# Single-precision products issued as left and right halves of the weights' columns

**Profiler page.** One profiled execution on the slowest core, in us unless ns is written; L12 is line 12 of the kernel. 1 busy time (PEld: TensorE's weight loads), 2 busy tenths in 40 slices (PEclk: granted clock), 3 DMA queues, 4 the chain that ended last, 5 costly groups with the idle time before them and its releaser, 6 DMA issues. The chain is left out here.

```text
span 3504.3 us, 72647 instructions
## 1 busy us (share of the span) xinstructions
PE 3308.1 (94%) x32106; PEld 2068.6 (59%) x32106; DVE 1858.6 (53%) x2564; ACT 1415.1 (40%) x2038; POOL 435.6 (12%) x302
## 2 busy tenths in 40 slices
PE   7998999999899898999998899999999999999999
PEld 3444767664444344998997456656644566657544
DVE  4665565664344733566664546655443366754442
ACT  3553454533365531333333435553322255533321
POOL 3000000002000001333432032300000132200000
PEclk9998999999899999999999999999999999999999
DMA  5102110104234643111111121001022211020211
GB/s 174 36 25 58 43 30 24 42 24 133 84 72 112 141 120 108 67 67 46 67 67 72 40 78 42 25 28 54 10 87 67 61 42 42 1 65 25 64 66 49
DMA packets 308337, 215.34 MB, mean 61 GB/s; under 512 B 125411, under 2 KB 283950, under 8 KB 305454
## 3 DMA queue, kind: packets, MB, share of 16 engines
q1 hardware_dynamic: 307608, 210.70, 20.1%
q10 hardware_dynamic: 442, 0.37, 0.0%
HBM read 173.26 MB, written 41.98 MB: 61 GB/s over the span
## 5 line engine op out<-in xcount | busy, mean ns | idle before, releaser
L142 PE MATMUL psum<-u,w_hi 128*128 128x512 f16 x2368 | 713.7, 384 | 38.9 <-ACT X L735 13.1
L142 PE MATMUL psum<-u,w_lo 128*128 128x512 f16 x1184 | 453.7, 383 | 0.0
L142 PEld LDWEIGHTS psum<-u,w_hi 128*128 128x128 f16 x2368 | 233.1, 99 | 328.3 <-issue 29.7
L1005 PE MATMUL psum<-w_hi,merged 128*128 128x512 f16 x768 | 233.7, 383 | 13.2 <-PEq L1712 7.3
L2557 DVE CUSTOM_DVE_ANT_0 probs_att<-psum,bias_att 128x1024 f32<-128x1024 f32 x128 | 156.8, 1225 | 165.2 <-PE psum L2352 164.7
L115 DVE SCALAR_TENSOR_TENSOR w_lo<-stage,w_hi 128x1024 f16<-128x1024 f32 x140 | 170.7, 1240 | 129.6 <-ACT w_hi L109 129.1
L2330 PE MATMUL psum<-u,w_hi 128*128 128x512 f16 x768 | 231.7, 384 | 6.7 <-PEq L1043 6.7
L1005 PE MATMUL psum<-held_hi_out,merged 128*128 128x512 f16 x768 | 231.3, 380 | 0.0
L142 PEld LDWEIGHTS psum<-u,w_lo 128*128 128x128 f16 x1184 | 116.8, 99 | 143.0 <-issue 5.7
L97 POOL TENSOR_TENSOR w_hi<-stage,w_scale 128x1024 f16<-128x1024 f32 x36 | 69.1, 1920 | 954.7 <-PE psum L2330 847.6
L175 PE MATMUL psum<-w_hi,u 128*128 128x128 f16 x2048 | 173.2, 220 | 0.0
(11 more groups left out here) (447 smaller groups left out, 6867.4 us busy)
## 6 DMA issues: line engine op xcount, KB each, us to landing
stage<-w_in SPq DMA_DIRECT2D x72, 512.0 KB, 5.0
X<-rwkv_chunks SPq DMA_DIRECT2D x14, 1792.0 KB, 7.6
stage<-ab_w_in SPq DMA_DIRECT2D x48, 512.0 KB, 4.9
stage<-rw_w_in SPq DMA_DIRECT2D x32, 512.0 KB, 4.3
rwkv_chunks<-work_rp SPq DMA_DIRECT2D x26, 512.0 KB, 5.6
stage<-w_out SPq DMA_DIRECT2D x24, 512.0 KB, 3.9
X<-x SPq DMA_DIRECT2D x16, 512.0 KB, 8.6
stage<-ab_w_out SPq DMA_DIRECT2D x16, 512.0 KB, 5.1
```

Of the source, the lines that this page charges most:

```text
L142: last = pe.matmul(K.psum[:, bank, :], w[:, k, :], u[:, k, cols], start=(k == 0 and n == 0), stop=(k == KT - 1 and n == 2))
L1005: last = pe.matmul(out, m[:, 2 * u + k, t * P:(t + 1) * P], w[:, at, w_cols], start=(u == 0 and k == 0 and n == 0), stop=(u == UH - 1 and ...
```

**Starting point.**

- median of 3 runs: 3504.69 us (3504.41 to 3507.06)
- the profiled execution: 3506.04 us, span 3504.3 us
- mean granted clock of TensorE: 0.979
- TensorE matmuls (PE): 3308.1 us busy, 94% of the span, 32106 records
- TensorE weight loads (PEld): 2068.6 us, 59%
- VectorE (DVE), ScalarE (ACT): 1858.6 us, 53%; 1415.1 us, 40%
- value products of attention (PE, L2380): 137.2 us busy, 1024 records

**Task.**

```python
# second mixer (gated linear attention, in chunks; 8 heads of 128)
out = (jnp.einsum("bhts,bhsv->bhtv", scores, v_c)
       + jnp.einsum("bhtd,bhdv->bhtv", q_c * jnp.exp(g_c), state))
new_state = (state * jnp.exp(g_end)[..., None]
             + jnp.einsum("bhsd,bhsv->bhdv", k_c * jnp.exp(g_end[:, :, None, :] - g_c), v_c))
...
# attention (4 heads of 128 value columns, 8 query blocks, 2 layers)
attn = p[:, :, 0] - lam * p[:, :, 1]
return jnp.einsum('bhqk,bkhd->bqhd', attn.astype(v.dtype), v)
...
# retention (4 heads, 8 chunks of 128, 2 layers)
out = (jnp.einsum('bhnm,bhmv->bhnv', inner, vi)
       + jnp.einsum('bhnd,bhdv->bhnv', qi * q_dec, R))
R = R * chunk_dec + jnp.einsum('bhmd,bhmv->bhdv', ki * k_dec, vi)
```

**Change tried.** A helper issues a product twice: the left 64 weight columns to output partitions 0 to 63, the right 64 to partitions 64 to 127, each with the whole moving operand. It replaces the plain matmul in five functions: state and output products of the second mixer, values of attention, state and output products of retention.

```diff
+def column_halves(pe, out, weights, moving, start, stop):
+
+    for side in range(2):
+        at = slice(64 * side, 64 * side + 64)
+        last = pe.matmul(out[at, :], weights[:, at], moving, start=start, stop=stop)
+    return last
...
                     for ch in range(NC):
-                        last = pe.matmul(in_chunks(B0)[:, ch, :], in_chunks(late[:, :])[:, ch, :],
-                                         v[:, ch, :], start=True, stop=True)
+                        last = column_halves(pe, in_chunks(B0)[:, ch, :], in_chunks(late[:, :])[:, ch, :],
+                                             v[:, ch, :], start=True, stop=True)
...
-                        pe.matmul(out, v[:, ch, :], st[:, ch, :], start=True, stop=False)
-                        last = pe.matmul(out, states[:, ch, :], in_chunks(qe[:, 1, :])[:, ch, :],
-                                         start=False, stop=True)
+                        column_halves(pe, out, v[:, ch, :], st[:, ch, :], start=True, stop=False)
+                        last = column_halves(pe, out, states[:, ch, :], in_chunks(qe[:, 1, :])[:, ch, :],
+                                             start=False, stop=True)
...
                     for n in range(4):
-                        last = pe.matmul(K.psum[:, O_BANK, (i % 4) * P:(i % 4 + 1) * P],
-                                         v_tiles[h % 2][:, half * 4 + n, :], turned[:, half, n, :],
-                                         start=(half == 0 and n == 0), stop=(half == 1 and n == 3))
+                        last = column_halves(pe, K.psum[:, O_BANK, (i % 4) * P:(i % 4 + 1) * P],
+                                             v_tiles[h % 2][:, half * 4 + n, :], turned[:, half, n, :],
+                                             start=(half == 0 and n == 0), stop=(half == 1 and n == 3))
...
                     for ch in range(TT):
-                        last = pe.matmul(chunks(OUT)[:, ch, :], k2_turned[:, ch, :], v[:, ch, :],
-                                         start=True, stop=True)
+                        last = column_halves(pe, chunks(OUT)[:, ch, :], k2_turned[:, ch, :], v[:, ch, :],
+                                             start=True, stop=True)
...
-                        pe.matmul(chunks(OUT)[:, ch, :], v[:, ch, :], scores[:, ch, :], start=True, stop=False)
-                        last = pe.matmul(chunks(OUT)[:, ch, :], state[:, ch, :], qk2[:, 0, ch * P:(ch + 1) * P],
-                                         start=False, stop=True)
+                        column_halves(pe, chunks(OUT)[:, ch, :], v[:, ch, :], scores[:, ch, :],
+                                      start=True, stop=False)
+                        last = column_halves(pe, chunks(OUT)[:, ch, :], state[:, ch, :],
+                                             qk2[:, 0, ch * P:(ch + 1) * P], start=False, stop=True)
```

**Effect.** The kernel now needs 1.1% more time.

The changed kernel took 3541.06 us (median of 4 runs, 3539.11 to 3545.67) against 3504.55 us for the kernel before, beside which it ran: the medians lie 36.5 us apart, a ratio of 1.0104. The ratio on record, worked out from the single runs, is 1.0112, with a 95% interval of 1.0097 to 1.0127. The profiled execution took 3540.83 us, its span is 3539.1 us, and the mean granted clock is 0.974 (0.979 before).

What follows compares the result with a forecast made beforehand. It took TensorE to bound the kernel where the change acts. With overlap cancelling the doubled streaming, 160 visits to the split array at 34 to 56 us, taken as 45, gave 3550 us, range 3500 to 3745.

Steps and rivals of the forecast that it cites:

- an even trade: Whole kernel: doubled passes break even only if left and right halves run side by side; time within 0.2%, chance 0.08.
- The halves overlap, and the streaming cancels: In the halved products, left and right tiles sharing rows run side by side, so doubled passes add no streaming; 3 in 4.
- the case without overlap: Rival over all 896 halved products: halves run one after the other, 199 us more plus the visits, up to 3745 us.
- entering and leaving the split array: At each of 160 groups of halved products: 0.21 to 0.35 us a visit, 34 to 56 us, taken as 45.
- The addition for a half that starts or ends alone: At the edges of each visit: about 0.1 us on top of the 0.21 us read from the 64-row passes.
- The visits of the second mixer: Sixteen of the 160 visits to the split array, charged like the rest at 0.21 to 0.35 us each.
- The chance on the other side: Halves overlap fully and the array splits without loss, saving about 2 us, 3503 us; faster by over 0.2%: chance 0.12.

**Why the prediction was right.**

It forecast 3550 us against 3541.06 measured, for the reason that was given; one term was mis-sized. The time alone says less: the range, 3500 to 3745, takes in both an even trade and no overlap at all. Its upper end is also no sum of its own terms: 3505 + 199 + 45 is 3749.

**The halves overlap, and the streaming cancels.** That left and right half run side by side the prediction took at 3 in 4, as none of its rows of the trace had shown it of two tiles that share their rows of the array. The kernel after shows it: a group of four halved products takes sixteen passes and 1.02 us from its start to the next group's, where four whole ones took 0.89; one after the other, the sixteen would need 16 x 0.111 = 1.78 us. So the 199 us that the prediction named for the case without overlap did not come. Nothing was there to win either: a whole product already paid only for the streaming of its moving operand, and its weight loads were hidden.

**The main cause of the slowdown is entering and leaving the split array, once for each group of halved products, and its cost does not grow with the number of products in the group.** With one product in each of the 128 attention groups halved, the kernel lost 38 us; with all four halved, the second mixer and retention left whole, 27 us; with the first and third halved, two visits a group, 79 us. With only the 32 groups of the second mixer and retention halved, 384 products, it lost 3.7 us. What stands behind the halves does matter: a visit cost 0.30 us where whole single-precision products follow them, and 0.21 us where projections or transposes do. The trace shows where: about 0.095 us passes between the last whole pass and the first half, and about 0.13 us more than the streaming passes until the group behind starts. Summed over all 128 groups, these losses and those in the first step behind a group are 27.3 us in the changed kernel, and 27.7, 39.0 and 80.4 us in the three others that halve values of attention, against 27, 38 and 79 us measured on those three as a whole.

The prediction read 0.21 us a visit from the 64-row passes of attention's logits, which also split the array. The mean over the 128 visits comes to the same figure, in part by luck: most visits cost 0.24 us (half-precision passes behind them) or 0.28 us (transposes), and the mean is lower because 24 groups stand behind short projection passes, where a group of whole products already lost 0.06 us, and a few behind waits.

Of entering and leaving the split array the Trainium skill says, in "TensorEngine Tiling (Array Packing)", section "Key Properties", that changing the tiling mode, and not just the tile, drains TensorE. The trace agrees as far as it goes: the first load of half-width weights starts 0.085 us after the pass before it has streamed, while before the change the first load of such a group started 0.21 us ahead of its own pass. Whether the array has to empty, or only the loads are held back at the change, no run separates.

**The addition for a half that starts or ends alone was mis-sized.** The prediction added up to 0.1 us to each visit for it and came to 45 us for 160 visits, 0.28 each; measured were 36.5 us, 0.23 each. No half starts alone: the two of a pair start 0.007 us apart. In the group that was looked at, 0.093 of the 0.225 us are the entry and 0.10 the exit. The second pair comes 0.05 us late, as its loads had not run ahead either, and the slightly faster pace of the halves gives 0.016 us of this back. The first step of the group behind, another 0.01 us for half-precision passes and 0.056 us for transposes, stood in no term.

**The visits of the second mixer cost less than the others.** The prediction charged its 16 visits like the rest. Its eight heads took 0.15 us more each, 1.2 us in all, and not 16 x 0.21 = 3.4; retention's 16 visits took 3.2 us. The second mixer's stretch as a whole took 454.6 us after the change and 455.0 before, but only because the kernel before lost 1.3 us there while TensorE ran at half clock, at a granted 0.51. In seven of the eight heads TensorE waits for VectorE or ScalarE ahead of the state products, and the entry disappears in that wait: from the pass before to the first state product it is 1.37 to 1.79 us before the change and 1.37 to 1.80 after. At the output products of these heads, where nothing is waited for, the same distance grew from 0.056 to 0.149 us.

The visits account for 27.3 + 3.2 + 1.2 = 31.7 of the 36.5 us. The two profiled executions differ by 34.8 us; 1.7 of the 3 us that are left fall on one stretch near the end, where the granted clock was 0.89 in the kernel after (3410 to 3425 us) and 1.00 at the same work before. The rest is not explained.

**The chance on the other side was rightly small.** For a faster kernel the array would have had to split without a loss, and the runs showed the loss at every visit that no wait covers. Inside a long run of halves a product does become cheaper, 0.218 against 0.224 us in retention's output groups, but 16 products give back 0.1 us, less than half of one visit.

**What to carry to other kernels.**

Splitting a product that already fills the array gained next to nothing in streaming time here (0.218 against 0.224 us a product); whatever the split costs at its edges is then a loss. Count the changes between whole and split passes, not the products: 128 short groups cost 27 us and 32 longer ones 3.7, and mixing whole and split products inside a group cost more than splitting all. A row of the same kernel that already makes such a change, like the 64-row logits here, gives the size of the price before anything is built. And look at the granted clock before a stage is said to be unchanged: one half-clock stretch of 3.4 us in the kernel before was enough to hide a loss of 1.2 us.

**What the runs showed of the hardware that was not expected.**

Left and right halves of 128-row weights, which read the same moving operand, run side by side, and in a long group slightly faster than the whole product. The output groups of retention show it. Kernel after, a halved product (4 passes) per row:

```profile
2431.63 0.39 PE L169 MATMUL psum<-qk_ret,state_ret 128*64 128x128 f32 x4
2431.84 0.39 PE L169 MATMUL psum<-scores_ret,v_ret 128*64 128x128 f32 x4
...
2434.68 0.39 PE L169 MATMUL psum<-qk_ret,state_ret 128*64 128x128 f32 x4
2435.00 3.70 PE L2733 MATMUL psum<-merged,twice_ret 128*128 128x512 f32 x8
```

Kernel before, a whole product (2 passes) per row:

```profile
2417.84 0.39 PE L2768 MATMUL psum<-qk_ret,state_ret 128*128 128x128 f32 x2
2418.07 0.39 PE L2767 MATMUL psum<-scores_ret,v_ret 128*128 128x128 f32 x2
...
2420.08 0.39 PE L2768 MATMUL psum<-qk_ret,state_ret 128*128 128x128 f32 x2
2420.30 3.60 PE L2725 MATMUL psum<-merged,twice_ret 128*128 128x512 f32 x8
```

From 2431.63 to 2434.68 lie 14 products, 0.218 us each; from 2417.84 to 2420.08 lie 10, 0.224 us each. At the end the order turns: after the last halved product the next group starts 0.32 us later, after the last whole one 0.22.

A transpose group that follows the halves pays as well. The line's busy time in attention was, in the kernel before:

```profile
L2366 PE MATMUL psum<-ident,attn_att 128*128 128x128 f32 x512 | 77.1, 273 | 0.8 <-issue 0.8
```

and in the kernel after:

```profile
L2374 PE MATMUL psum<-ident,attn_att 128*128 128x128 f32 x512 | 80.6, 280 | 0.8 <-issue 0.8
```

These are 3.5 us more for an unchanged number of transposes, 62 of whose 128 groups follow a visit: 0.056 us each. Behind the halves their first load starts together with its pass, at 2257.63; in the kernel before it started 0.11 us ahead (2239.42 against 2239.53).
